# One decoder layer on eight cores: x weighted for both value projections, 24 piece slots, and a new order of blocks

## The edit

Only the keys (MK, AK) are still split. For both kinds of values x is weighted first: mLSTM by the decayed scores, attention by the softmax weights, each kept as a high and a low fp32r part. The token-major x that this takes is not loaded any more: TensorE turns u by products with an fp32r identity, and ScalarE and VectorE copy the result over u. The 256 positions are ordered so that the core's own are the last 64 (zeros ahead of position 0 for the early groups), so the own window and own x are slices of the one x that is loaded. The counts of the three windows go into the mask as a logarithm, and the softmax denominators come out of the Exp. The gates are projected from x in fp32. The block order changes, and the first half of the output projection runs between the two halves of the attention values. There are 24 slots with windows of use. The residual is added by TensorE into the sums of the down projection. x comes in two loads of 1 MB, and the rows of a weight piece lie 9 KB apart instead of 8 KB.

```diff
+PITCH = 4 * COLS + 256
+X_IN_SLOTS = 2
+B_SLOTS = 3
-SLOTS = PIECES + X_SLOTS + U_SLOTS + A_SLOTS
+SLOTS = PIECES + X_SLOTS + B_SLOTS + U_SLOTS + A_SLOTS + 2
...
-BLOCKS = [("MK", 0), ("MQ", 0), ("MO", 0), ("AK", 0), ("MO", 1), ("AQ", 0), ("MV", 0), ("MV", 1), ("AK", 1), ("AQ", 1),
-          ("AV", 0), ("AV", 1)]
-SPLIT_KINDS = ("MK", "AK", "AV")
+BLOCKS = [("MK", 0), ("MQ", 0), ("MO", 0), ("MO", 1), ("AK", 0), ("AQ", 0), ("AQ", 1), ("AK", 1)]
+SPLIT_KINDS = ("MK", "AK")
...
+PLAN = [(kind, n, q) for kind, n in BLOCKS for q in range(IN_CH)]
+PLAN += [("MV", 0, kt) for kt in range(KD)]
+PLAN += [("AV", 0, kt) for kt in range(KD // 2)] + [("OM", n, q) for n in range(2) for q in range(OUT_CH)]
+PLAN += [("AV", 0, kt) for kt in range(KD // 2, KD)] + [("OM", n, q) for n in range(2, NB) for q in range(OUT_CH)]
+PLAN += [("OA", n, q) for n in range(NB) for q in range(OUT_CH)]
...
-JOINS = ([-LEAD] * PIECES + [U_DONE] * 3 + [VALUES0 + KD - SEEN_LEAD] * 2
-         + [OUT0] * U_SLOTS + [end_of("AK", 1) + 7, end_of("AQ", 1) + 6])
+A_LAST = (18, 13)
+TURN_END = end_of("AK", 1) + 8
+KEYS_DONE, KEY_LAST = end_of("AK", 1) + 11, 55
+WINDOWS = ([[(-LEAD, ALWAYS)]] * PIECES + [[(U_DONE, ALWAYS)]] * X_IN_SLOTS + [[(-LEAD, ALWAYS)]] * (X_SLOTS - X_IN_SLOTS + B_SLOTS)
+           + [[(AV_AT[KD // 4 * i + KD // 4 - 1], ALWAYS)] for i in range(IN_CH // CHUNK)]
+           + [[(end_of("AK", 1), ALWAYS)]] * (U_SLOTS - IN_CH // CHUNK)
+           + [[(-LEAD, A_LAST[i]), (TURN_END, ALWAYS)] for i in range(A_SLOTS)]
+           + [[(KEYS_DONE, KEY_LAST)], [(end_of("AQ", 1) + 1, ALWAYS)]])
...
+def _place(p, user, free_at):
+
+    at, slot, last = min(w for w in _state if p <= w[2])
+    _state.remove((at, slot, last))
+    _state.append((free_at, slot, last))
+    before = _users[slot][-1] if _users[slot] else None
+    _users[slot].append(user)
+    return slot, before
...
+    c[:, K_ABS:K_ABS + S] = np.tile(np.where(seen.T > 0, np.log(np.maximum(seen.T, 1.0)) * AD ** 0.5, NEG), (2, 1))
...
-                sp.dma_start(x_in[:, k, :], xw[:, k, :]).then_inc(x_landed[n], 16)
+                sp.dma_start(raw_x[:, PIECE * COLS * n:PIECE * COLS * (n + 1)], xw[n]).then_inc(x_landed[n], 16)
...
-                sp.dma_start(slot, weights[p]).then_inc(piece_landed[SLOT[p]], 16)
+                sp.dma_start(slot, weights[p, :, 0:PIECE * COLS]).then_inc(piece_landed[SLOT[p]], 16)
...
+            for kt in range(1, KD):
+                pool.wait_ge(x_squared, kt + 1)
+                if kt > 1:
+                    pool.wait_ge(x_added, kt - 1)
+                pool.tensor_tensor(sum_sq, sum_sq, x_sq[:, kt % 3, :], ALU.add).then_inc(x_added, 1)
...
+            def value_chunk(c, kind, kt):
+
+                wait_piece(c)
+                pe.wait_ge(seen_ready, kt + 1 + (KD if kind == "AV" else 0))
+                w = chunk_at(c)
...
+                    for n in range(APAIRS):
+                        for i in range(2):
+                            head = 2 * n + i
+                            mm = pe.matmul(bank[AV_BANK][T * i:T * i + T, AD * n:AD * n + AD],
+                                           seen_a[:, kt % 2, T * head:T * head + T],
+                                           w[:, n // 2, AD * (head % 4):AD * (head % 4) + AD],
+                                           start=kt == 0 and n == 0, stop=kt == KD - 1, skip_group_check=True)
...
-                            mm = pe.matmul(bank[SEEN_BANK[kt % 3]][:, 0:MH * T], xt[:, j, P * kt:P * kt + P], sd[:, j, :],
-                                           start=j == 0, stop=j == NJ - 1)
+                            mm = product(bank[MV_SEEN_BANK[kt % 2]][:, 0:MH * T], x_tok[:, kt, 0, j, :], x_tok[:, kt, 1, j, :],
+                                         sd_hi[:, j, :], sd_lo[:, j, :], start=j == 0, stop=j == NJ - 1)
                         mm.then_inc(seen_summed, 1)
+                    if s == AV_SEEN_AT[kt]:
...
+                            mm = product(bank[AV_SEEN_BANK[kt % 2]][:, :].rearrange("p (n c) -> p n c", n=APAIRS),
+                                         x_tok[:, kt, 0, j, :], x_tok[:, kt, 1, j, :], p_hi[:, :, j, :], p_lo[:, :, j, :],
+                                         start=j == 0, stop=j == NJ - 1)
+                        mm.then_inc(seen_summed, 1)
...
+                        for part in range(2):
+                            for j in range(NJ):
+                                first = P * (2 * part + j)
+                                mm = pe.matmul(x_turn_bank(kt)[:, first:first + P], u_all(kt, part)[:, P * j:P * j + P], ident_r,
+                                               start=True, stop=True)
+                        mm.then_inc(x_turned, 1)
...
-                            mm = pe.matmul(bank[6 + n % 2][T * i:T * i + T, 0:AD + 1], p_t[:, n, j, T * i:T * i + T],
-                                               v_tok[:, j, 2 * n + i, :], start=j == 0, stop=j == NJ - 1)
...
-                            mm = pe.transpose(bank[(7, 4)[n]][0:T, P * k:P * k + P], h_t[:, n, k, :], ident)
+                            pe.matmul(bank[DOWN_BANK[n]][0:T, P * k:P * k + P], h_t[:, n, k, :], ident, start=k == 0, stop=False,
+                                      skip_group_check=True)
...
-                pe.matmul(bank[4 + i][0:T, 0:COLS // 2], stack2[:, 0:T], own_sb[:, i // 2, COLS // 2 * (i % 2):COLS // 2 * (i % 2 + 1)],
-                          start=True, stop=True).then_inc(last_summed, 1)
...
+    padded = np.pad(np.stack(pieces), ((0, 0), (0, 0), (0, PITCH - PIECE * COLS)))
```

More of the change, by code:

```diff
@@ L22 @@
 W = HALO + T
-XW = S + W
 KD = D // P
@@ L65, with end_of @@
 IN_CH = KD // CHUNK
[L68 to L75, removed]
 OUT_CH = IN_CH // 2
 NB = D // COLS
-OUT1 = OUT0 + NB * OUT_CH
-FFN0 = OUT1 + NB * OUT_CH
+PLAN = [(kind, n, q) for kind, n in BLOCKS for q in range(IN_CH)]
[3 more added lines that the diff above has]
+PLAN += [("OA", n, q) for n in range(NB) for q in range(OUT_CH)]
+def end_of(kind, n):
+    return max(c for c, (k, m, q) in enumerate(PLAN) if (k, m) == (kind, n)) + 1
+MV_AT = [PLAN.index(("MV", 0, kt)) for kt in range(KD)]
+AV_AT = [PLAN.index(("AV", 0, kt)) for kt in range(KD)]
+SEEN_LEAD = 2
+FFN0 = len(PLAN)
 GROUPS = FF // COLS
@@ L94 @@
 N_PIECES = CHUNKS // CHUNK
[L97 removed]
+SPLIT = [c for c in range(FFN0) if PLAN[c][0] in SPLIT_KINDS]
 PLACE = {c: i for i, c in enumerate(SPLIT)}
[L100 removed]
 U_DONE = IN_CH - 1
[L102 to L107 removed]
+A_LAST = (18, 13)
+ALWAYS = N_PIECES
+U0_SLOT = PIECES + X_SLOTS + B_SLOTS
+A0_SLOT = U0_SLOT + U_SLOTS
+KEY_SLOT, OWN_SLOT = A0_SLOT + A_SLOTS, A0_SLOT + A_SLOTS + 1
+TURN_END = end_of("AK", 1) + 8
[5 more added lines that the diff above has]
+           + [[(KEYS_DONE, KEY_LAST)], [(end_of("AQ", 1) + 1, ALWAYS)]])
+SLOT, BEFORE, LANDING = [], [], []
+_users = [[] for _ in range(SLOTS)]
+_state = [(at, slot, last) for slot, windows in enumerate(WINDOWS) for at, last in windows]
+def _place(p, user, free_at):
[5 more added lines that the diff above has]
+    return slot, before
 for _p in range(N_PIECES):
[L109 to L110 removed]
+    _slot, _before = _place(_p, _p, CHUNK * _p + CHUNK - (LEAD if CHUNK * _p in PLACE else 0))
     SLOT.append(_slot)
+    BEFORE.append(_before)
     LANDING.append(SLOT.count(_slot))
[L113 removed]
+KEY_USED = max(CHUNK * _p + CHUNK for _p in range(N_PIECES) if SLOT[_p] == KEY_SLOT)
+A_EARLY = [max(CHUNK * _p + CHUNK for _p in range(A_LAST[i] + 1) if SLOT[_p] == A0_SLOT + i) for i in range(A_SLOTS)]
 _n = [0]
@@ L367, in build @@
-        SCORES_AT = [M_NORM_AT + 1, M_NORM_AT + 4, AQ_END[1] + 7, AV_END[0] + 2]
-        A_SUM_AT = [AV_END[0] + 3, AV_END[0] + 4, AV_END[1] + 1, AV_END[1] + 2]
-        A_NORM_AT = A_SUM_AT[3] + 1
-        R2_AT, RES_AT = FFN0 + 6, FFN0 + 10
-        OUT_END = [OUT1 + (n + 1) * OUT_CH for n in range(NB)]
+        GATES_AT = MK_END
+        Z_AT = SPREAD_AT + 1
+        LOGF_AT = Z_AT + 10
+        M_TURN_AT = LOGF_AT + 8
+        DECAY_AT = M_TURN_AT + 5
+        M_SCORES_AT = DECAY_AT + 2
+        M_NORM_AT = MV_END + 1
@@ new lines, in build @@
+        HM_AT, HM_TURN_AT = M_NORM_AT + 3, M_NORM_AT + 5
+        K_NORM_AT = [AK_END[0] + 3, AK_END[1] + 1]
+        K_TURN_AT = [K_NORM_AT[0] + 11, K_NORM_AT[1] + 5]
+        Q_NORM_AT = [AQ_END[0] + 2, AQ_END[1] + 1]
+        Q_TURN_AT = [Q_NORM_AT[0] + 5, Q_NORM_AT[1] + 4]
+        SCORES_AT = [K_TURN_AT[0] + 3, K_TURN_AT[0] + 6, K_TURN_AT[1] + 1, K_TURN_AT[1] + 3]
+        A_NORM_AT = AV_END
+        R2_AT, RES_AT = FFN0 + 6, FFN0 + 10
+        OUT_END = [end_of("OA", n) for n in range(NB)]
@@ L373, in build @@
+        ENDS = [(end_of(kind, n), kind, n) for kind, n in BLOCKS + [("MV", 0), ("AV", 0)]]
+        X_TURN_LATE = 10
+        X_TURN_AT = [AK_END[1] - IN_CH + 1 + kt // CHUNK for kt in range(KD)]
+        MV_SEEN_AT = [MV_AT[kt - kt % 2] - SEEN_LEAD for kt in range(KD)]
+        AV_SEEN_AT = [AV_AT[kt - kt % 2] for kt in range(KD)]
         block = ctx.enter_context(nc.Block())
```

(146 more changed lines are left out.)

532 lines of the change are left out of this document (251 added, 281 removed).

## The program it belongs to

```
u = rms_norm(x) ; proj = u @ w_in                     # 2048 x 6152
mq, mk, mv, mo, mi, mf, aq, ak, av = split(proj)
q, k of mLSTM = silu(causal_short_conv(mq, mk))       # 4 heads, q/k 128, v 256
hm = mLSTM(q, k, mv, gates i and f)                   # chunkwise in the reference, stabilised
hm = rms_norm(hm) * sigmoid(mo)
qa, ka = rope(rms_norm(aq)), rope(rms_norm(ak))       # 8 heads of 128
ha = three dilated causal windows over qa, ka, av, combined by softmax denominators
ha = rms_norm(ha)
h = x + concat(hm, ha) @ w_out                        # 2048 x 2048
u2 = rms_norm(h)
out = h + (silu(u2 @ w_gate) * (u2 @ w_up)) @ w_down  # 5632 wide
```

## Baseline

| what | value |
|---|---|
| time, median of 3 (lowest, highest) | 616.2 us (614.12, 617.75) |
| the profiled execution's own time | 612.55 us |
| its span, slowest core (all cores) | 610.8 us (601.2 to 610.8) |
| PE, weight load, DVE, ACT busy | 498.2, 263.2, 119.0, 109.7 us |
| chain that ended last | DMA 50%, PE 42%, DVE 4%, ACT 2% |
| HBM traffic | 188.83 MB read, 310 GB/s over the span |
| granted clock of cores 0 to 7 | 0.933, 0.944, 0.986, 0.989, 0.980, 0.991, 0.989, 0.989 |

### Its profile

How to read it: one execution, slowest core, us unless ns; L and a number is a source line. 1 busy time by engine, 2 the same in 40 slices (tenths; PEclk the granted TensorE clock), 3 DMA queues, 4 the chain that set the end, 5 groups by cost and what they waited for, 6 DMA issues and landing times.

```text
span 610.8 us, 6636 instructions; the slowest of 8 cores (601.2 to 610.8 us)
## 1 busy us (share of the span) xinstructions
PE 498.2 (82%) x2866; PEld 263.2 (43%) x2866; DVE 119.0 (19%) x226; ACT 109.7 (18%) x172; POOL 13.2 (2%) x20
## 2 busy tenths in 40 slices
PE   2999799999979999999998766676767766666666
PEld 2999478656747777434332212121212121212122
DVE  3614741402545441111100000000000000000001
ACT  4612743224433232000100000000000000000000
POOL 0000001000110000111000000000000000000000
PEclk9899899999998888888888899999898999999999
DMA  8999994998988833999999999999999999999994
GB/s 210 338 341 341 343 329 159 323 335 299 331 278 280 274 130 137 291 342 342 343 347 346 321 344 347 346 350 329 335 344 343 346 345 327 333 343 348 342 345 164
DMA packets 27836, 189.52 MB, mean 310 GB/s; under 512 B 3232, under 2 KB 3616, under 8 KB 5536
## 3 DMA queue, kind: packets, MB, share of 16 engines
q1 hardware_dynamic: 27664, 188.58, 91.3%
q0 software_dynamic: 144, 0.52, 0.3%
HBM read 188.83 MB, written 0.26 MB: 310 GB/s over the span
## 4 chain that ended last, share of the span: by engine, by line
DMA 50%; PE 42%; DVE 4%; ACT 2%; issue 1%; SPq 0%; POOL 0%; ACTq 0%; DVEq 0%
DMA raw_late<-weights 20%; DMA raw_x<-weights 17%; DMA raw<-weights 13%; PE bank L702 9%; PE bank L683 7%; PE bank L685 6%; PE bank L684 6%; PE bank L754 3%; PE bank L938 3%; PE bank L737 3%; PE bank L763 1%; DVE area_c L1107 1%; ACT w_hi L480 1%; PE bank L835 0%; PE bank L976 0%
## 5 line engine op out<-in xcount | busy, mean ns | idle before, releaser
L702 PE MATMUL bank<-raw_late,area_c 128*64 128x512 f32 x352 | 89.3, 632 | 35.9 <-DMA raw_late<-weights 35.9
L702 PE MATMUL bank<-raw_x,area_c 128*64 128x512 f32 x240 | 62.6, 642 | 23.0 <-DMA raw_x<-weights 23.0
L702 PE MATMUL bank<-raw,area_c 128*64 128x512 f32 x192 | 49.7, 637 | 17.8 <-DMA raw<-weights 17.8
L702 PEld LDWEIGHTS bank<-raw_late,area_c 128*64 128x64 f32 x352 | 23.5, 142 | 92.3 <-issue 50.6
L1341 DVE COPY area_e<-bank 128x512 f32<-128x512 f32 x11 | 7.6, 691 | 271.8 <-PE bank L702 271.8
L683 PE MATMUL bank<-w_hi,u_store 128*128 128x512 f32 x128 | 54.4, 425 | 0.0
L667 ACT ACTIVATE area_e<-bank 128x512 f32<-128x512 f32 x11 | 6.6, 597 | 260.1 <-PE bank L702 260.1
L685 PE MATMUL bank<-w_hi,u_store 128*128 128x512 f32 x128 | 52.4, 410 | 0.0
L684 PE MATMUL bank<-w_lo,u_store 128*128 128x512 f32 x128 | 52.4, 409 | 0.0
L1074 DVE TENSOR_TENSOR w_lo<-raw,w_hi 128x1024 fp32r<-128x1024 f32 x29 | 35.1, 1222 | 54.2 <-ACT w_hi L480 54.2
L702 PEld LDWEIGHTS bank<-raw_x,area_c 128*64 128x64 f32 x240 | 16.2, 144 | 64.0 <-issue 36.7
(11 more groups left out here) (212 smaller groups left out, 459.4 us busy)
## 6 DMA issues: line engine op xcount, KB each, us to landing
raw<-weights SPq DMA_DIRECT2D x55, 1024.0 KB, 17.3
raw_x<-weights SPq DMA_DIRECT2D x55, 1024.0 KB, 32.3
raw_late<-weights SPq DMA_DIRECT2D x48, 1024.0 KB, 33.2
area_a<-weights SPq DMA_DIRECT2D x14, 1024.0 KB, 32.8
raw_x<-xw SPq DMA_DIRECT2D x7, 324.0 KB, 12.6
raw_x<-x_tok SPq DMA_DIRECT2D x2, 1024.0 KB, 22.9
raw_late<-weights SPq DMA_DIRECT2D x2, 512.0 KB, 30.9
con<-shape_consts SPq DMA_DIRECT2D x1, 836.0 KB, 18.2
```

Source lines behind the costliest of these rows:

```text
L702: mm = pe.matmul(ps[T * k:T * k + T, :], tile(k), w[:, k, :], start=start, stop=stop)
```

## Measured

The kernel now needs 8.3% less time.

The changed kernel takes 566.49 us (median of 4, 566.06 to 566.72) where the kernel before takes 616.98 us (614.12 to 618.17) on the same chip: the ratio is 0.9175, 95% interval 0.9155 to 0.9195. The profiled execution took 566.57 us, its slowest core spans 564.5 us. On another chip the ratio was 0.9193 (0.9174 to 0.9212).

The account below looks back on a forecast made before the run. Transfers were taken to bound the kernel from 320 us on, TensorE ahead of that, with DMA idling on full slots. 616.2 - 38 (stalls) - 10 (bytes) - 1 (tail) = 567 us, 8 times in 10 between 556 and 586.

Parts of the forecast that it names:

- The stalls, 38 us in the sum: DMA idling on full slots in 92-107, 138-198 and 198-245 us costs about 8.0, 7.6 and 22.0 us; most should go.
- 22 of its 38 us: Stretch 198 to 245 us: 180 GB/s while attention values are split and multiplied, seven late slots shut; costs about 22.0 us.
- about 12 instead of 7: Slots: the change opens about 12 early instead of 7, and frees the late ones while the values run.
- The bytes, 10 us in the sum: Token-major x, windows, constants and own x no longer moved: some 3.4 MB, or 10 us at 339 GB/s.
- On TensorE hardly less: Split value blocks, about 45 us busy, give way to weighting x, turning x and short fp32 products, about 40 us.
- Once there are slots TensorE's speed no longer matters: Ahead of the last stage, TensorE's speed stops mattering if its lag ends within that stage, busy 195 of 283 us.
- The tail, 1 us: End of the kernel: the tail loses a product and a copy, about 1 us.
- The row spacing, nothing: Weight pieces: the larger row spacing is taken as neither gain nor loss.
- The way to the other side: Rows 9 KB apart slow every transfer; at 10% less, 305 GB/s, kernel about 628 us; chance of slower 0.025.

## Afterwards

### Why the prediction held, and which steps of it missed

**The main cause.** The kernel became 50.5 us faster above all because the weight transfers no longer stop while TensorE is behind. Before, they ran at 158, 296 and 180 GB/s in three stretches (92 to 107, 138 to 198 and 198 to 245 us) in which the queue waited for slots. Now they run at 334 to 340 there and at a full rate up to the tail. In the profiled executions the spans differ by 46.3 us: 36.1 us are idle transfers that are gone, 10.2 us are fewer bytes. With the slots alone put back (18, opening as before, all else of the change kept) the kernel took 591.1 instead of about 564 us: 27 us. With the slots put back and 22 us of TensorE work added it took 610.3 us, where the kernel before takes 614.6 on that chip.

**The stalls, 38 us in the sum.** As idle time their size was about right: by bytes and rate the span lost 36.1 us of it, the tail's part among them. But slots alone do not make it. The change with 18 slots was still 23.5 us faster than the kernel before on the same chip (614.6 to 591.1 us), of which the bytes explain some 10 us; about 13 us are left for TensorE's shorter work and the new order, which no run tells apart. Slots and TensorE's pace act together: 22 us more of TensorE work cost 19 us with 18 slots and 5 us with 24, and the slots are worth 41 us with that work and 27 without. The part of one of them has no single size, it depends on the other. The 38 us also are those of core 0: on core 5, at a granted clock of 0.91 and more in them, the same three stretches (148, 310 and 220 GB/s) lack 30 us.

**How near the sum came.** 567 us were forecast and 566.5 measured, but the terms that the runs bear out make 46.3 us and not 49: the 1 us of the tail lies within the 36.1, and these are 2 less than the 38. The other 4.2 us come from executions of the kernel before that were longer than its profiled one. That the two meet within 1 us is in part luck.

**Which slots.** The prediction put 22 of its 38 us on the stretch in which the seven late slots were shut, 198 to 245 us. With only those seven shut until the values end, the kernel took 570.7 us, 4 to 7 us more; with the early ones withheld as well 591.1 us. The slots that are open early carry most: with them and the late ones withheld, the missing bytes of 15 to 180 us alone are worth 31.7 us at full rate. The prediction also counted them low, about 12 instead of 7: 12 are open at the start against 4, and 14 once u is made against 7.

**The bytes, 10 us in the sum.** Right: 3.44 MB less are 10.2 us at 339 GB/s, and three extra loads of 1 MB at the start (3.15 MB, 9.3 us) brought the kernel to 575.7 us, 9.2 to 11.6 us above the changed kernel on two other chips. So bytes count in full at the start, 500 us ahead of the end, since the queue hardly stops in between. From 320 to 550 us every core of every trace here moves 338 to 341 GB/s. The Trainium skill, "HBM Reference", Specifications, gives about 358 GB/s to each of two cores that stream from one memory domain at once. The measured rates lie about 5% under that.

**"On TensorE hardly less": right for the exchange, wrong for the kernel.** The prediction took the 45 us that TensorE is busy between 198 and 245 us for the split attention values and set about 40 us against them, turning x among these. The split values began at 187 us already and took 51 us on a core at full clock. Their replacement takes 39 us and turning x 8.1 us more, 47 together, so 40 was too low as well and the exchange gave some 3 us. But leaving the output projection out, TensorE is through with the attention values 20.5 us sooner, and most of that lies elsewhere: the gates, now projected in fp32 from x, went from 7.7 to 1.9 us, the weighting of x for the mLSTM, now in fp32r products, from 18.1 to 13.4 us, and waits of 4.6 us for the rotated keys and of 3.2 and 1.5 us for others are down to 0.3 and 1.0. Against this the first wait, for the first split weights, grew from 8.6 to 12.3 us. The prediction had no term for these, and what each is worth in the kernel's time was not tried.

**"Once there are slots TensorE's speed no longer matters" was too strong.** The one run that tested it added 22 us of TensorE work, and the 24 slots absorbed some 17 of them. Then they ran full between 224 and 250 us (274 instead of 339 GB/s), and the kernel took 569.2 us, 5 us more. Those 22 us are about what the change took off TensorE's work, so without that some 5 us of the gain would probably be missing; this is argued from that run, which adds its work at another place. The two errors lean against each other: TensorE got faster by more than forecast, and its speed mattered more than forecast.

**The tail, 1 us.** The last product with a weight piece ends 4.8 us ahead of the end of the span in the kernel before and 4.0 us in the changed one: 0.8 us.

**The row spacing, nothing.** Right: 564.1 us with rows 9 KB apart and 563.5 us with 8 KB, on one chip. The way to the other side that was named, 9 KB rows that lower the rate of every transfer by 10%, did not come: between 15 and 180 us the slowest core moves 338 to 342 GB/s with 9 KB and 339 to 341 with 8 KB. The Trainium skill, "DMA: Bandwidth & Descriptors", Latency and other measured facts, has copies whose row pitch is a large power of two: 207 GB/s at 512 KiB, 103 at 4 MiB, and 214 once 4 KiB are added to the latter. No run here has such a pitch; at 8 KB there is nothing for padding to give back.

### What to carry to other kernels

Where a stream of weights sets the end, count the bytes that were not moved in each stretch and divide by the full rate: that bounds what transfers that never stop can give. Here it was 38 us against 36.1 us of idle time that went; the buffers' own part was 27 us, or 41 with TensorE 22 us slower. The chain of waits doesn't show it, for it follows the engine that is behind and looks the same with the queue stalled or running. To know what a faster engine is worth, ask how far the buffers let the stream run ahead of it; here the buffers that are open early were worth about 20 us and the seven late ones 4 to 7, and past the lead the engine's time counts again.

### What the runs showed of the hardware that I had not expected

The kernel before differs among chips, 617.0, 614.6, 614.0 and 610.2 us, more than the changed one, 566.5 and 564.1 us. In its profile TensorE's granted clock is 0.81 of 2.4 GHz, between the levels of 1.2 and 2.4 GHz, on cores 0 and 1 from 198 to 320 us, after TensorE was busy 55 of 60 us; on cores 2, 3 and 5, which run the same program, it is 1.00 in the same stretches. The stretch 198 to 245 us moves 180 GB/s on core 0 and 220 on core 5, and their spans are 610.8 and 601.2 us. The Trainium skill, "TensorE: Matmul & The Clock Gate", Seeing it yourself, describes a peak-current limiter that takes a whole die to 13/16 (0.81) of the clock once three of its cores run dense products. The level agrees with the rows; that two cores of the die show 1.00 does not. In the profile of the changed kernel, core 6, which the slots have made less dependent on TensorE, no stretch shown here is under 0.99. The other executions of the kernel before point the same way. On two chips (614.6 and 614.0 us) cores with a mean granted clock of 0.930 to 0.945 have a median span of about 610 us and cores at 0.98 and more one of 603; on the chip with 610.2 us no core is under 0.975. So the lower clock goes with a kernel before that is some 4 us slower; that it is all of the difference among chips was not tried.
